# A hybrid SSM, attention and mixture-of-experts layer: four reorderings ahead of the routing, fp32 rows for the experts, a nineteenth ring place, and the first gather in four quarters

## The diff under test

- Ahead of the routing: ScalarE evacuates `qi0` before the exponentials of the parameters, whose transposes move to banks 6 and 7; ScalarE splits the unit `ao3+2` before the square root of the gated norm; three `gated_lo` subtractions stand between attention gates; the transposes of the second tile of `xn1` stand between the two halves of `vx1`.
- From the cross-attention's output on: the second residual add of VectorE stands before the inverse mean of the first tile; the logits of tile 0 are summed before those of tile 1; two of the four residual sums stand before the ranking and two behind it (three and one before). Four small operations of the group choice become two pairs, one for each tile.
- The experts' rows are one fp32 tensor `xn`, and not an fp32r pair `xn_hi`, `xn_lo`. `S` is fp32.
- The 8 KB that are free in its stead are a nineteenth place, with piece 20 in it, loaded once the cross-attention has its values.
- The first gather takes the rows of four experts only, in quarters of two `k` each: two ahead of the first layer, two in it. The other four experts are gathered in the first group of four, after its first layer.

```diff
-MOE_RING = 18
+MOE_RING = 19
...
-        moe_piece = [t[:, 2048 * h:2048 * h + 2048] for t in moe_slot + [moe_buf] for h in range(2)]
+        moe_last = place("moe_last", [P, 2048], "misc", skip=8 * KB)
+        moe_piece = ([t[:, 2048 * h:2048 * h + 2048] for t in moe_slot for h in range(2)] + [moe_last[:, :]]
+                     + [moe_buf[:, 2048 * h:2048 * h + 2048] for h in range(2)])
...
         cbm = place("cbm", [P, N_GROUPS, 384], "misc", skip=14 * KB)
-        xn_hi = place("xn_hi", [P, NT, KT, P], "misc", F32R)
-        xn_lo = place("xn_lo", [P, NT, KT, P], "misc", F32R, skip=8 * KB)
+        xn = place("xn", [P, NT, KT, P], "misc")
...
+            sp.wait_ge(xo_ready, X_HEADS)
+            first_load(20)
...
             first_load(16)
             first_load(17)
             sp.wait_ge(residual_in, 1)
-            sp.wait_ge(xn_lo_done, NT)
+            sp.wait_ge(xn_done, NT)
             first_load(18)
...
+            evac("qi0", qiT[:, 0, :])
...
             for b in range(4):
-                evac(f"qi{b}", qiT[:, b, :])
                 if b >= 1:
+                    evac(f"qi{b}", qiT[:, b, :])
...
             norm_stats(1, memx, memn, between=UN["ao2"] + 2)
+            split_hi_through(UN["ao3"] + 2)
             act.wait_ge(gn_ms, 1)
             nc.scalar.activation(rs_bc, rs_bc, ACT.Sqrt).then_inc(gn_rstd, 1)
-            split_hi_through(UN["ao3"] + 2)
...
                 act.wait_ge(rstd_done, 6 + i)
-                nc.scalar.activation(xn_hi[:, i, :, :], xres[:, i, :].rearrange("p (c k) -> p k c", k=KT), ACT.Copy,
-                                     scale=st[:, 14 + i:15 + i]).then_inc(xn_hi_done, 1)
+                nc.scalar.activation(xn[:, i, :, :], xres[:, i, :].rearrange("p (c k) -> p k c", k=KT), ACT.Copy,
+                                     scale=st[:, 14 + i:15 + i]).then_inc(xn_done, 1)
...
             dve.wait_ge(prm_tr, 1)
-            nc.vector.tensor_copy(prm[:, 0:136], bank[4][:, 0:136]).then_inc(prm_ready, 1)
-            tt(wr[:, :, :], wr[:, :, :], bank[4][:, 136:144].unsqueeze(2).to_broadcast([P, KT, 36]), ALU.mult)\
+            nc.vector.tensor_copy(prm[:, 0:136], bank[6][:, 0:136]).then_inc(prm_ready, 1)
+            tt(wr[:, :, :], wr[:, :, :], bank[6][:, 136:144].unsqueeze(2).to_broadcast([P, KT, 36]), ALU.mult)\
                 .then_inc(prm_ready, 1)
-            nc.vector.tensor_copy(dskip, bank[5][:, 0:16]).then_inc(prm_ready, 1)
+            nc.vector.tensor_copy(dskip, bank[7][:, 0:16]).then_inc(prm_ready, 1)
...
             split_lo_through(UN["ao0"] + 2)
             y_out(15)
-            for b in range(11, 16):
-                gated_lo(b)
+            gated_lo(11)
+            gated_lo(12)
...
             for b in range(8):
                 att_gate(b)
+                if b in (0, 1, 2):
+                    gated_lo(13 + b)
...
             for i in range(NT):
                 rows_turned(0, i)
             residual_add("xo", 1, 0)
+            residual_add("xo", 1, 1)
             inverse_mean_of_rows(3, 0)
-            residual_add("xo", 1, 1)
             for i in range(NT):
                 rows_turned(1, i)
             inverse_mean_of_rows(3, 1)
             iota_b = iota32[:, :].unsqueeze(1).to_broadcast([P, TURN, CAP])
-            def select(turn):
...
+            def select(turn, first=0, n=TURN):
                 for i in range(NT):
-                    pc = pos_all[:, i, bass.ds(TURN * turn, TURN)].unsqueeze(2).to_broadcast([P, TURN, CAP])
-                    last = tt(S[:, i, :, :], iota_b, pc, ALU.is_equal)
+                    pc = pos_all[:, i, bass.ds(TURN * turn + first, n)].unsqueeze(2).to_broadcast([P, n, CAP])
+                    last = tt(S[:, i, first:first + n, :], iota_b[:, 0:n, :], pc, ALU.is_equal)
                 last.then_inc(m_sel, 1)
-
-            def rows_lo(i):
-
-                dve.wait_ge(xn_hi_done, i + 1)
-                stt(xn_lo[:, i, :, :], xres[:, i, :].rearrange("p (c k) -> p k c", k=KT), st[:, 14 + i:15 + i],
-                    xn_hi[:, i, :, :].bitcast(F32), ALU.mult, ALU.subtract).then_inc(xn_lo_done, 1)
...
-            link(tt(oh_g, glog, over(gmx, GROUPS), ALU.is_equal))
-            link(tt(oh_g, oh_g, rev4.unsqueeze(1).to_broadcast([P, NT, GROUPS]), ALU.mult))
+            for i in range(NT):
+                last = stt(oh_g[:, i, :], glog[:, i, :], gmx[:, i:i + 1], rev4, ALU.is_equal, ALU.mult)
+            link(last)
             link(nc.vector.tensor_reduce(out=tmp2, in_=oh_g, axis=AXX, op=ALU.max))
-            link(tt(oh_g, oh_g, over(tmp2, GROUPS), ALU.is_equal))
-            link(ts_(pen, oh_g, -1.0, -NEG, ALU.add, ALU.mult))
+            for i in range(NT):
+                last = ts_(pen[:, i, :], oh_g[:, i, :], tmp2[:, i:i + 1], NEG, ALU.not_equal, ALU.mult)
+            link(last)
...
-            rows_lo(0)
...
-            select(0)
+            select(0, 0, FOUR)
             nc.vector.tensor_reduce(out=most, in_=bank[5][:, 64:96], axis=AXX, op=ALU.max).then_inc(counts_read, 1)
-            rows_lo(1)
+            select(0, FOUR, FOUR)
...
             later_passes()
             for n in range(QUADS - 2):
                 four_experts(n, n % 2, n - 1 if n >= 2 else None, 6 * n, n + 1,
...
                     w = use_unit(f"{prefix}{c}{half}")
                     if sem is not None:
                         pe.wait_ge(sem, halves[half])
+                    if half == 1 and between is not None:
+                        between()
                     for i in range(NT):
...
                 if b == 0:
-                    pe.wait_ge(prm_ready, 3)
                     pe.wait_ge(k_copied, 32)
...
             tm_steps("vx", 0, m_parts)
-            transposes(xn1)
-            tm_steps("vx", 1, m_parts)
+            transposes_of(xn1, 0)
+            tm_steps("vx", 1, m_parts, between=lambda: transposes_of(xn1, 1))
...
                 for k in range(4 * c, 4 * c + 4):
-                    last = mm(bank[4 + i][:, 0:36], tT[:, k, P * i:P * i + P], wr[:, k, :], start=(k == 0), stop=(k == KT - 1))
+                    last = mm(logits_bank(i)[:, 0:36], tT[:, k, P * i:P * i + P], wr[:, k, :], start=(k == 0), stop=(k == KT - 1))
...
             pe.wait_ge(xexp_done, 8)
-            for i in range(NT):
-                rows_turned(1, i)
-            for c in range(2):
-                for i in range(NT):
-                    router_logits(c, i)
+            rows_turned(1, 0)
+            router_logits(0, 0)
+            rows_turned(1, 1)
+            router_logits(1, 0)
+            router_logits(0, 1)
+            router_logits(1, 1)
             def residual_sum(i, c):
                 return mm(acc_bank[i][c][:, :], ident[:, :], xres[:, i, 512 * c:512 * c + 512], start=True,
                           stop=False, skip_group_check=True)
-            for i, c in ((0, 0), (0, 1), (1, 0)):
-                residual_sum(i, c)
+            for c in range(2):
+                residual_sum(0, c)
             pe.wait_ge(rmask, 1)
             m_t = rt[:, 320:384].rearrange("p (i n) -> p i n", i=NT)
...
             mm(bank[5][:, 32:64], tri[:, :], m_t[:, 1, :], start=False, stop=True)
             mm(bank[5][:, 64:96], ones[:, :], m_t[:, 0, :], start=True, stop=False)
             mm(bank[5][:, 64:96], ones[:, :], m_t[:, 1, :], start=False, stop=True).then_inc(rpos, 1)
-            residual_sum(1, 1).then_inc(residual_in, 1)
-
-
-            def gather(turn, b0=2):
-
-                pe.wait_ge(m_sel, turn + 1)
-                for q in range(4):
...
-                    if q >= 2:
-                        pe.wait_ge(m_xg, 4 * turn + q - 1)
+            for c in range(2):
+                last = residual_sum(1, c)
+            last.then_inc(residual_in, 1)
+
+
+            def gather(rnd, banks=(2, 3, 2, 3), first=0, n=TURN, qs=range(4)):
+
+                pe.wait_ge(m_sel, rnd + 1)
+                for q in qs:
+                    if q >= 2 and banks[q] == banks[q - 2]:
+                        pe.wait_ge(m_xg, 4 * rnd + q - 1)
+                    if banks == FIRST_ROWS and q == 0:
+                        pe.wait_ge(xn_done, NT)
+                    if banks == FIRST_ROWS and q == 3:
+                        pe.wait_ge(counts_read, 1)
                     for k in (2 * q, 2 * q + 1):
+                        c0 = CAP * n * (k % 2)
                         for i in range(NT):
-                            for part in (xn_hi, xn_lo):
-                                last = mm(bank[b0 + q % 2][:, 256 * (k % 2):256 * (k % 2) + 256], part[:, i, k, :], S[:, i, :, :],
-                                          start=(i == 0 and part is xn_hi), stop=(i == NT - 1 and part is xn_lo))
+                            last = mm(bank[banks[q]][:, c0:c0 + CAP * n], xn[:, i, k, :], S[:, i, first:first + n, :],
+                                      start=(i == 0), stop=(i == NT - 1))
                     last.then_inc(m_gath, 1)
-            def first_gather():
-
```

(84 more changed lines are left out.)

## What the kernel has to compute

```python
u = rms_norm(x)
z, xbc, dt_raw, q, k, v, qi, ki, wi, g_ssm, g_att = split(u @ w_in)
y_ssm = ssm_branch(z, xbc, dt_raw, ...) @ w_ssm_out    # gated RMSNorm inside
y_att = dsa_branch(q, k, v, qi, ki, wi) @ w_att_out    # an indexer picks the keys
x = x + (sigmoid(g_ssm) * y_ssm + sigmoid(g_att) * y_att) @ w_mix_out
x = x + cross_attention(rms_norm(x), rms_norm(mem), w_xq, w_xkv, w_xo)
# hierarchical MoE: the top group of 4, then the top 2 of its 8 experts
t = rms_norm(x)
for e in range(32):                    # comb is zero where e was not picked
    hid = silu(t @ w_e_gate[e]) * (t @ w_e_up[e])      # 1024 -> 512
    out = out + comb[:, e:e + 1] * (hid @ w_e_down[e]) # 512 -> 1024
return rms_norm(x + out)
```

## Baseline

| what | value |
|---|---|
| median of 3 runs | 957.16 us |
| the profiled execution's own time | 958.65 us |
| its span | 956.8 us |
| PE busy, whole span | 765.6 us (80%) |
| PE busy from 40 to 360 us | 316.6 of 320 us |
| PE busy from 600 to 957 us | 218.9 of 357 us |
| DMA from 600 to 957 us | share 0.98, 407 GB/s |
| DMA from 530 to 540 us | 424 GB/s |
| DMA from 940 to 957 us | 132 GB/s |
| read from HBM in all | 275.54 MB |

### Profiler output for the unedited kernel

The page is one execution under the profiler, slowest core; times in us unless marked ns, Lnnn a source line. Parts: engine busy times, 40 slices in busy tenths (PEclk is TensorE's granted clock), DMA queues, the critical chain, the costliest instruction groups (busy, mean ns, idle before and its releaser), DMA issues.

```text
span 956.8 us, 13129 instructions
## 1 busy us (share of the span) xinstructions
PE 765.6 (80%) x5399; PEld 545.0 (57%) x5399; DVE 406.9 (43%) x751; ACT 302.7 (32%) x495; POOL 140.8 (15%) x131
## 2 busy tenths in 40 slices
PE   5999999999999999989899665656656556675665
PEld 5899998898889999879774222111221212221121
DVE  4899886768977763563555011000110000110001
ACT  5565666658684443453350000000000000100002
POOL 1001359838950000000000000000000000000000
PEclk9999999999999999999999879787797878778687
DMA  8655454444456669647378999999999999999995
GB/s 223 191 176 177 151 161 132 133 133 133 133 157 193 180 218 359 216 156 288 126 266 332 422 422 421 422 421 422 421 420 422 421 421 421 422 421 421 422 420 212
DMA packets 110518, 277.58 MB, mean 290 GB/s; under 512 B 13106, under 2 KB 76770, under 8 KB 86906
## 3 DMA queue, kind: packets, MB, share of 16 engines
q1 hardware_dynamic: 110170, 275.95, 76.7%
q10 hardware_dynamic: 288, 0.79, 0.2%
HBM read 275.54 MB, written 1.05 MB: 289 GB/s over the span
## 4 chain that ended last, share of the span: by engine, by line
PE 45%; DMA 32%; DVE 7%; SPq 6%; ACT 5%; issue 3%; POOL 2%; DVEq 0%; ACTq 0%
DMA moe<-in_w_e_down_dram 12%; DMA moe<-in_w_e_up_dram 11%; PE bank L1677 10%; PE bank L1678 9%; PE bank L1679 9%; DMA moe<-in_w_e_gate_dram 8%; SPq L484 6%; PE bank L2133 5%; ACT hi_w L749 3%; PE bank L2165 2%; DVE lo_w L1102 2%; PE bank L1861 1%; PE bank L1987 1%; PE bank L1764 1%; POOL qiT L660 1%
## 5 line engine op out<-in xcount | busy, mean ns | idle before, releaser
L2133 PE MATMUL bank<-moe,xg 128*32 128x512 f32 x1008 | 166.8, 816 | 114.7 <-DMA moe<-in_w_e_up_dram 57.7
L1102 DVE TENSOR_TENSOR lo_w<-raw_w,hi_w 128x2048 fp32r<-128x2048 f32 (+1 forms) x72 | 157.8, 2197 | 74.7 <-ACT hi_w L749 74.3
L1677 PE MATMUL bank<-u_hi,hi_w 128*128 128x256 f32 x616 | 177.2, 288 | 0.3 <-DVE work L1278 0.3
L2133 PEld LDWEIGHTS bank<-moe,xg 128*32 128x32 f32 x1008 | 44.4, 143 | 228.3 <-issue 227.7
L1679 PE MATMUL bank<-u_hi,lo_w 128*128 128x256 f32 x616 | 174.1, 283 | 0.0
L1678 PE MATMUL bank<-u_lo,hi_w 128*128 128x256 f32 x552 | 156.1, 283 | 0.0
L749 ACT ACTIVATE hi_w<-raw_w 128x2048 fp32r<-128x2048 f32 (+1 forms) x72 | 128.4, 1786 | 33.0 <-PE bank L1679 23.2
L1677 PEld LDWEIGHTS bank<-u_hi,hi_w 128*128 128x128 f32 x616 | 118.0, 192 | 3.5 <-issue 3.2
L1679 PEld LDWEIGHTS bank<-u_hi,lo_w 128*128 128x128 f32 x616 | 118.0, 192 | 0.0
L2165 PE MATMUL bank<-moe,moe_buf 128*32 128x512 f32 x512 | 73.5, 725 | 40.8 <-DMA moe<-in_w_e_down_dram 38.4
L1678 PEld LDWEIGHTS bank<-u_lo,hi_w 128*128 128x128 f32 x552 | 105.8, 192 | 0.0
(11 more groups left out here) (328 smaller groups left out, 1271.5 us busy)
## 6 DMA issues: line engine op xcount, KB each, us to landing
moe<-in_w_e_gate_dram SPq DMA_DIRECT2D x64, 1024.0 KB, 26.5
moe<-in_w_e_up_dram SPq DMA_DIRECT2D x62, 1024.0 KB, 26.9
moe<-in_w_e_down_dram SPq DMA_DIRECT2D x56, 1024.0 KB, 26.8
raw_w<-in_w_in_dram SPq DMA_DIRECT2D x34, 1024.0 KB, 5.6
raw_w<-in_w_ssm_out_dram SPq DMA_DIRECT2D x8, 1024.0 KB, 5.8
raw_w<-in_w_xkv_dram SPq DMA_DIRECT2D x8, 1024.0 KB, 6.1
moe<-in_w_e_down_dram SPq DMA_DIRECT2D x12, 512.0 KB, 9.0
raw_w<-in_w_att_out_dram SPq DMA_DIRECT2D x4, 1024.0 KB, 5.1
```

Source lines behind the costliest of these rows:

```text
L1102: tt(raw_at(lo_w, m), raw_at(raw_w, m), hi_at(m).bitcast(F32), ALU.subtract).then_inc(lo_done, 1)
L1677: mm(dst, left[0], right[0], start=first, stop=False)
L2133: last = mm(ps[CAP * a:CAP * a + CAP, :], xg[:, k, P * o + CAP * a:P * o + CAP * a + CAP], w[:, k % (KT // 2), :], start=(k == 0), stop=(k ...
```

## Measured

Change in run time: -1.4%.

The changed kernel takes 943.52 us (median of 4 runs, 943.17 to 948.05) against 957.74 us (957.04 to 960.48) of the kernel before on the same chip: a ratio of 0.9859, with a 95% interval of 0.9828 to 0.989. That is 14.2 us less, and the forecast was 945.0 us.

What follows compares the result with a forecast made beforehand. The PE bounds the kernel until about 500 us, the DMA stream from 514 us to the end. Gains of 5.5 (ahead of the routing) + 4 (passage) + 2.5 (nineteenth place) = 12 us give 945 us, range 940.5 to 951.5 us.

Steps and rivals of the forecast that it cites:

- That the PE bounds the part ahead and the DMA the rest: Whole kernel: the PE bounds it until about 500 us, the DMA from 514 us to the end at some 421 GB/s.
- Ahead of the routing, 5.5 of 7.9 us: PE ahead of the routing: reorderings put work into its waits; 5.5 of 7.9 us counted, some turning into later waits.
- three waits of the PE: Ahead of the routing: 4.4 us for the gain of the turned rows, 2.2 us for gates, 1.3 us for qi0.
- The discount: Ahead of the routing: only 5.5 of the 7.9 us counted, as some should turn into a later wait.
- At the passage, 4 us: Where the DMA takes over from the PE, around 500 to 514 us: first eight products some 4 us earlier, 4 us won.
- the dip: DMA at the passage: 114 then 260 GB/s in two 4 us stretches, 4.4 us not moved; to close but for 0.5 us.
- The nineteenth place, 2.5 us: Weight stream: piece 20 is loaded while the DMA is not full, so one piece fewer is left, 2.5 us.
- That the fp32 gathers of later turns cost nothing: Behind 514 us: fp32 gathers cost the PE more, but it waits for weights there anyway.

## Afterwards

### Why the prediction was right, and where it was off

The main cause of the measured 14.2 us: the places of the first experts' weights come free 11.3 us earlier (511.2 us before, 499.9 after, the end of the first eight products with experts' weights), and the stream of weights behind that is one piece of 1 MB shorter (434.4 us before, 431.9 after). 11.3 + 2.5 = 13.8 us is just what the last weights come earlier by: the last products with them start at 945.58 us before and at 931.75 after. This is the account of one execution of each kernel. In a second traced execution of the changed kernel, at 947.3 us, the places came free at the same time and the stream took 435.5 us, so the 11.3 us stand more firmly than the 2.5. The remaining 1.1 us of the 14.9 us between the two profiled spans is the ending, where the granted clock was at 0.50 from 947 to 949 us in the trace of the kernel before and at 1.00 in the same work of the changed one.

- **That the PE bounds the part ahead and the DMA the rest, and that an earlier PE moves the end.** It held. With the reorderings ahead of the cross-attention's output alone the kernel took 950.2 us against 957.0, 6.8 us less.
- **Ahead of the routing, 5.5 of 7.9 us.** The prediction added up three waits of the PE to 7.9 us and took 2.4 off for waits that come back. The term was too small: the traces show 7.8 us, and the kernel with these reorderings alone was 6.8 us faster. The discount itself was about right. The waits that are left or came back are 0.6 us on gates, 1.1 us without a releaser and 0.9 us on other work of VectorE, 2.6 us in all. What failed is that the largest wait was priced by its row alone. Before, the PE waited 4.4 us for the gain of the turned rows, and the granted clock behind it was 0.66 of 2.4 GHz on average over 4 us (0.50 from 414 to 416 us) and 0.91 in the next 4 us; with the transposes in two parts it is 1.00 throughout. That clock is worth about (1 - 0.66) x 4 + (1 - 0.91) x 4 = 1.7 us, an estimate from these windows, and 4.4 + 1.7 - 1.1 us for the wait without a releaser is 5.0, near the 4.9 us below. Measured by how much earlier ScalarE starts to split the same weights, the three places gave 0.9 us (qi0 and the parameters), 2.0 us (gates) and 4.9 us (transposes). About 0.8 us of the 7.8 is in neither the waits nor this clock and isn't settled. With the transposes together again the changed kernel's first products ended 4.3 us later in its trace; its time, 952.6 us (949.1 to 954.5), was 7.5 to 9.1 us longer, and what it lost beyond the 4.3 us is open. The Trainium skill, on the page "TensorE: Matmul & The Clock Gate", in the section "HAM oscillation — how this bites in real kernels", describes a PE that comes back from a wait at half of its clock; the traces with the wait and without it agree.
- **At the passage, 4 us, with the dip closed but for 0.5 us.** In size it was near: 3.5 us earlier products of experts and 3.3 us more moved by the DMA in the 37 us there. The dip was not closed as told: in the changed kernel the DMA still moved only 344 GB/s from 500 to 508 us, 1.5 us short of full. The 3.5 us came with the fp32 rows and the half gather: with all reorderings but the old rows, the old gather and eighteen places, the first experts' group started at 501.1 us, 3.05 us later than in the changed kernel, and the kernel took 949.1 us. Of that, 2.05 us is the gather ahead of the first group, 3.83 us there and 1.78 in the changed kernel; the other 1.0 us went with residual sums that ran at half of the clock there. The eighteen places have no part in it: with them alone put back, the group started at 497.7 us. Most of the gather's 2.05 us is that only half of it stands ahead, since the same gather whole, in fp32, takes 3.57 us; with it whole the changed kernel took 947.9 us. What the fp32 rows give without the half gather wasn't measured by itself.
- **The nineteenth place, 2.5 us.** The stream is 2.5 us shorter from the first eight products on, in the first traces of the kernel before and after, but 1.1 us longer than before in the second trace of the changed kernel, so that the size is not shown by the traces. By the times the place does pay: without it the changed kernel took 948.1 us, 3.0 to 4.6 us more than with it. The two medians of the changed kernel differ by 1.6 us, so 2.5 us is not told from 4.
- **That the fp32 gathers of later turns cost nothing.** It held as far as the traces go. The gather of a turn of eight experts keeps the PE busy for 7.07 us where it was 4.07 (the first two such turns of each trace), but from 560 to 900 us the DMA moves 421 GB/s in both kernels, and the PE waits for weights. An fp32 product with 128 columns takes 3.57 / 16 = 0.22 us. The Trainium skill, on the page "FP8 and Floating Point Precision", in the section "TensorE Precision Notes", counts four passes for fp32; 4 x 128 columns at 2.4 GHz are 0.21 us, an estimate by that page, and this trace agrees.

The parts measured by time: 6.8 us for the part ahead, about 1.5 us for the later orders (949.1 against 950.2, each beside its own runs of the kernel before; their 95% intervals overlap, so this is hardly told from nothing), and 4.0 to 5.6 us for the rows, the half gather and the place. The rows and the place hang together, since the place stands where the low rows stood.

### What to carry to other kernels

Where a stream of loads fills the rest of the kernel, look for the instruction that frees the first buffers of that stream: when it ends earlier, the end moves with it, and a piece that is loaded while the DMA still has time to spare shortens the stream. Here reorderings that save no work at all, ahead of that instruction, brought 6.8 us of the 7.8 by which they moved it. And count a long wait of the PE with what followed it here: half of the clock for some microseconds.

### What the runs showed that I had not expected

- The same kernel, with its PE in step within 0.2 us, streamed to 931.8 us in one execution and to 935.3 us in another. Of the 3.6 us, 2.0 us lie in two windows of 8 us at the passage (344 and 413 GB/s against 277 and 375, which is 0.84 MB). From 530 to 930 us both move 420 GB/s; where the other 1.6 us went isn't settled. So differences of 2 to 4 us between single executions say little here, and even two medians of this kernel are 1.6 us apart.
- The granted clock at the passage differs from execution to execution and kernel to kernel, and no wait of the PE of some length stands ahead of it. With the gather whole, it stayed at 1.2 GHz from about 489 to 499 us, and four records of residual sums then took 3.32 us and not 1.80. Whether the other order had a part in that wasn't tried.
- The queue of SyncE had no slack. I had taken it for busy until 501.2 us in the changed kernel, 1.3 us beyond the first eight products, from one row of its timeline that merges six loads and the waits between them. In fact it issued nothing from 496.6 us until 499.94 us, 0.06 us behind these products. With the gather whole it was 504.46 us, behind products that ended at 504.3; these had moved by 4.4 us, and the last weights came 4.5 us later. A merged row has to be taken apart before its length is read as work.
